# Two of the 64 key tiles of each attention unit exponentiated on VectorE instead of ScalarE

## The diff under test

In each of the units 1 to 14 the fourth whole group of the unit (`SIDE`) gives its last two tiles to VectorE. ScalarE exponentiates one tile of it. VectorE reads the other two from PSUM once, scaled by 1/512 of the softmax scale and bounded below, into float32 `y_side` (1,024 columns), evaluates a polynomial of degree four in it, squares it nine times and writes bfloat16 `p_side`. Scores of the group after next wait for that first read as well as for the exponential. The values products of the two tiles move to the unit's last values call. `side_exp(u)` stands in VectorE's program after the `h_step`s or the memory work of the unit and before its output copies. The three buffers lie where `wzu` is loaded, so this load moves from before the attention to the start of its last unit. The semaphore `sq_last` is merged into `sqf`.

```diff
--- before.py
+++ after.py
@@ -228,6 +228,14 @@
     NS = 64 * NU
     NG = -(-NS // GS)
     OTB = (2, 5)
+
+
+    SW = 2
+    SIDE = {-(-64 * u // GS) + 3: u for u in range(1, NU - 1)}
+    SIDE_POW = 9
+    y_side = B(156, [SW * 512], F32)
+    t_side = B(160, [SW * 512], F32)
+    p_side = B(164, [SW, 512], BF16)
 
 
     qmT = B(188, [4, 1024], BF16)
@@ -542,6 +550,8 @@
                 w.wait_ge(sg("kv_out"), 4 * K15 + 2 + g)
             else:
                 w.wait_ge(sg("exp"), g - NB + 1)
+                if g - NB in SIDE:
+                    w.wait_ge(sg("side"), 2 * SIDE[g - NB] - 1)
             if g == LATE_K:
                 k_tr(K15)
                 w.wait_ge(sg("k_cp"), NT)
@@ -553,15 +563,21 @@
         def values(g, u):
 
             hk = units[u][0] // 4
-            mine = [(i, n % 64) for i, n in enumerate(group(g)) if n // 64 == u]
+            mine = [(pp[g % 4][:, i], n % 64) for i, n in enumerate(group(g)) if n // 64 == u]
+            if g in SIDE:
+                mine = mine[:GS - SW]
+            if mine[-1][1] == 63 and 0 < u < NU - 1:
+                w.wait_ge(sg("side"), 2 * u)
+                first = GS * (-(-64 * u // GS) + 4) - SW - 64 * u
+                mine = [(p_side[:, i], first + i) for i in range(SW)] + mine
             for j in (3, 0, 1, 2):
                 if u == 0 and mine[0][1] == 0:
                     w.wait_ge(sg("q_scl"), 8)
                     w.wait_ge(sg("kv_out"), 4 * NT)
                 if mine[0][1] == 0:
                     w.wait_ge(sg("o_raw"), 2 * (u - 1) + (1 if j == 3 else 2))
-                for i, kt in mine:
-                    m = pe.matmul(psum[:, out_at(j):out_at(j) + 129], lhsT=pp[g % 4][:, i, j * 128:(j + 1) * 128],
+                for probs, kt in mine:
+                    m = pe.matmul(psum[:, out_at(j):out_at(j) + 129], lhsT=probs[:, j * 128:(j + 1) * 128],
                                   rhs=V[:, kt, 128 * hk:128 * hk + 129], start=(kt == 0 and j in (3, 0)), stop=kt == 63,
                                   skip_group_check=True)
                 if mine[-1][1] == 63 and j in (3, 2):
@@ -888,7 +904,7 @@
             if g is None:
                 return
             if u == 31:
-                w.wait_ge(sg("sq_last"), 1)
+                w.wait_ge(sg("sqf"), 32)
             else:
                 w.wait_ge(sg("sq_in"), sq_ops(u))
             mm(bank(6 + u // 16), ones, sq2[g % 2], g in (0, 4), u % 16 == 15).then_inc(sg("ssq"), 1)
@@ -1137,7 +1153,7 @@
 
         w.wait_ge(sg("q_mm"), 8)
         for g in range(NG):
-            n = len(group(g))
+            n = GS - SW if g in SIDE else len(group(g))
             w.wait_ge(sg("scores"), g + 1)
             ev(pp[g % 4][:, 0:n], bank(GS * (g % NB), n).rearrange("p (a b) -> p a b", b=512), AF.Exp, scale=SCALE).then_inc(sg("exp"), 1)
             if g == 0:
@@ -1229,7 +1245,7 @@
                 ev(sqf[u % 2], x_u, AF.Square).then_inc(sg("sqf"), 1)
             else:
                 w.wait_ge(sg("ssq"), 7)
-                ev(sq2[0], x_u, AF.Square).then_inc(sg("sq_last"), 1)
+                ev(sq2[0], x_u, AF.Square).then_inc(sg("sqf"), 1)
             if u == 18:
                 w.wait_ge(sg("ssq"), 4)
                 ev(r2a[0], bank(6), AF.Sqrt, scale=1.0 / D, bias=eps_col).then_inc(sg("r2a"), 1)
@@ -1470,6 +1486,32 @@
             dve.scalar_tensor_tensor(out=hT[:, 2 * q + c, t * 512:(t + 1) * 512], in0=xo[q % 2][:, c], scalar=g_mix[2 * q + c],
                                      in1=r_bc[t], op0=ALU.mult, op1=ALU.mult).then_inc(sg("h"), 1)
 
+        def side_exp(u):
+
+            g = -(-64 * u // GS) + 3
+            n = 2.0 ** SIDE_POW
+            w.wait_ge(sg("scores"), g + 1)
+            own()
+            dve.tensor_scalar(out=y_side, in0=psum[:, 512 * (GS * (g % NB + 1) - SW):512 * GS * (g % NB + 1)],
+                              scalar1=SCALE / n, scalar2=-128.0 / n, op0=ALU.mult, op1=ALU.max).then_inc(sg("side"), 1)
+            w.wait_ge(sg("side"), 2 * u - 1)
+            dve.tensor_scalar(out=t_side, in0=y_side, scalar1=1.0 / 24.0, scalar2=1.0 / 6.0, op0=ALU.mult,
+                              op1=ALU.add).then_inc(step.up(), 1)
+            own()
+            tt_(t_side, t_side, y_side, ALU.mult).then_inc(step.up(), 1)
+            for c in (0.5, 1.0):
+                own()
+                dve.scalar_tensor_tensor(out=t_side, in0=t_side, scalar=c, in1=y_side, op0=ALU.add,
+                                         op1=ALU.mult).then_inc(step.up(), 1)
+            own()
+            dve.tensor_scalar(out=t_side, in0=t_side, scalar1=1.0, scalar2=None, op0=ALU.add).then_inc(step.up(), 1)
+            for i in range(SIDE_POW - 1):
+                own()
+                tt_(t_side, t_side, t_side, ALU.mult).then_inc(step.up(), 1)
+            own()
+            w.wait_ge(sg("av"), 2 * u)
+            tt_(p_side.rearrange("p a b -> p (a b)"), t_side, t_side, ALU.mult).then_inc(sg("side"), 1)
+
         def out_copy(u, k):
 
             w.wait_ge(sg("av"), 2 * u + k + 1)
@@ -1532,6 +1574,8 @@
                 mem_gain(0)
             if u == 15:
                 mem_gain(1)
+            if 0 < u < NU - 1:
+                side_exp(u)
             out_copy(u, 0)
             out_copy(u, 1)
             out_norm(u)
@@ -2075,7 +2119,6 @@
             x_load(H)
         w.wait_ge(sg("kv_mm"), 4 * NT)
         load(wqm, wqm_d, sg("d_wqm"))
-        load(wzu, wzu_d, sg("d_wzu"))
         w.wait_ge(sg("k_ss"), 2 * NT)
         pool.tensor_scalar(out=k_ss, in0=k_ss, scalar1=1.0 / 128.0, scalar2=EPS, op0=ALU.mult, op1=ALU.add).then_inc(sg("k_pow"), 1)
         w.wait_ge(sg("k_pow"), 1)
@@ -2088,6 +2131,8 @@
         pool.tensor_scalar(out=mem_ms, in0=mem_ms, scalar1=EPS, scalar2=None, op0=ALU.add).then_inc(sg("p_eps"), 1)
         w.wait_ge(sg("p_eps"), 1)
         pool.tensor_tensor(out=mem_rs, in0=mem_ms, in1=m_half[:, 0:2], op=ALU.pow).then_inc(sg("mem_rs"), 1)
+        w.wait_ge(sg("av"), 2 * (NU - 1))
+        load(wzu, wzu_d, sg("d_wzu"))
         w.wait_ge(sg("scores"), NG)
         load(wmkv[:, 8:16], wmkv_d[:, 8:16, :], sg("d_wmkv"))
         for n in range(8):
```

## The program it belongs to

```python
h = rms_norm(x, norm_mix)
q, k, v, zg, qm, gate_logits = split(h @ w_in)
q = rope(rms_norm(q, q_norm)); k = rope(rms_norm(k, k_norm))

# branch A, 8192 keys for each query
s = einsum('bqgrd,bkgd->bgrqk', qblk * HEAD_DIM ** -0.5, k).astype(float32)
p = softmax(s, axis=-1).astype(v.dtype)
o = einsum('bgrqk,bkgd->bqgrd', p, v)
y_attn = o @ w_attn_o

# branch B uses the u half of zg, branch C the memory tokens
y_gmlp = chunked_gmlp(gelu(zg), ...) @ w_gmlp_o
y_mem = memory_attention(qm, mem_n, ...) @ w_mem_o
x = x + (g_a * y_attn + g_g * y_gmlp + g_m * y_mem) @ w_out
x = x + square(relu(rms_norm(x, norm_ffn) @ w_up)) @ w_down
```

## Where the time went without the edit

| | before |
|---|---|
| device time, three runs | 2246.78, 2324.1, 2601.94 us (median 2324.1) |
| the profiled execution's own time | 2243.03 us |
| its span, slowest core (all cores) | 2241.5 us (2229.0 to 2241.5) |
| busy: TensorE matmul / VectorE / ScalarE | 98% / 53% / 43% |
| the chain that ended last, share of ScalarE line L1018 | 18% |
| granted TensorE clock, mean | 0.996 |
| `wzu`, 2048 KB in SBUF, issue to landing | 28.8 us |
| each of the 16 `wp` blocks, 2048 KB, issue to landing (median) | 13.7 us |

### Its profile

The page is one execution under the profiler, slowest core; times in us unless marked ns, Lnnn a source line. Parts: engine busy times, 40 slices in busy tenths (PEclk is TensorE's granted clock), DMA queues, the critical chain, the costliest instruction groups (busy, mean ns, idle before and its releaser), DMA issues.

```text
span 2241.5 us, 37362 instructions; the slowest of 8 cores (2229.0 to 2241.5 us)
## 1 busy us (share of the span) xinstructions
PE 2196.3 (98%) x14393; PEld 1145.4 (51%) x14393; DVE 1178.1 (53%) x2007; ACT 961.8 (43%) x1174; POOL 69.9 (3%) x129
## 2 busy tenths in 40 slices
PE   6899999999999999999999999999999999999999
PEld 2455546777777764544444444444444444444444
DVE  2667675111111133556666653577665764765576
ACT  2666648999999962311111111234014204302410
POOL 1000000000000011000000000000000000000000
PEclk9999999999999999999999999999999999999999
DMA  9999805000102112443344347534754664565564
GB/s 187 185 192 198 171 1 115 23 28 30 29 20 77 39 39 48 93 87 76 76 94 94 76 114 187 132 99 110 187 132 99 158 176 95 117 167 140 103 180 140
DMA packets 33772, 241.60 MB, mean 108 GB/s; under 512 B 3648, under 2 KB 3904, under 8 KB 16320
## 3 DMA queue, kind: packets, MB, share of 16 engines
q0 software_dynamic: 13968, 153.26, 36.4%
q1 hardware_dynamic: 19632, 85.95, 11.1%
HBM read 368.34 MB, written 24.12 MB: 175 GB/s over the span
## 4 chain that ended last, share of the span: by engine, by line
PE 73%; ACT 19%; DMA 4%; DVE 2%; issue 2%; POOL 0%; DVEq 0%; SPq 0%; ACTq 0%; POOLq 0%
PE psum L950 33%; PE psum L401 27%; ACT arena L1018 18%; PE psum L810 11%; DVE arena L1299 2%; DMA arena<-xT_all 2%; DMA arena<-xT_own 1%; DMA arena<-wq 1%; PE psum L426 1%; PE psum L404 1%; PE psum L564 1%; POOL arena L2022 0%; DVE arena L1814 0%; DVE arena L1389 0%; DVEq L34 0%
## 5 line engine op out<-in xcount | busy, mean ns | idle before, releaser
L401 PE MATMUL psum<-arena 128*128 128x512 bf16 (+2 forms) x4297 | 984.9, 374 | 33.1 <-DMA arena<-xT_all 22.2
L1018 ACT ACTIVATE arena<-psum 128x1536 bf16<-128x1536 f32 (+3 forms) x570 | 600.6, 1187 | 874.9 <-PE psum L950 495.7
L950 PE MATMUL psum<-arena 128*128 128x512 bf16 x3472 | 750.6, 379 | 1.3 <-DVE arena L1299 1.3
L1299 DVE TENSOR_TENSOR arena<-arena 128x1024 bf16<-128x1024 bf16 (+7 forms) x1096 | 641.8, 627 | 62.3 <-PE psum L401 18.8
L401 PEld LDWEIGHTS psum<-arena 128*128 128x128 bf16 (+1 forms) x4297 | 390.6, 98 | 432.3 <-issue 52.1
L950 PEld LDWEIGHTS psum<-arena 128*128 128x128 bf16 x3472 | 338.9, 98 | 412.9 <-issue 5.2
L1299 DVE TENSOR_TENSOR arena<-arena,psum 128x512 f32<-128x512 f32 x462 | 316.7, 686 | 382.9 <-PE psum L950 185.5
L1018 ACT ACTIVATE arena<-arena 128x512 bf16<-128x512 f32 (+4 forms) x375 | 283.1, 764 | 282.3 <-DVE arena L1299 214.4
L564 PEld LDWEIGHTS psum<-arena 128*128 128x128 bf16 x4096 | 259.8, 97 | 81.9 <-issue 1.6
L564 PE MATMUL psum<-arena 128*128 128x129 bf16 x4096 | 288.7, 219 | 0.3 <-ACT arena L1018 0.3
L810 PE MATMUL psum<-arena 128*128 128x512 bf16 x1176 | 260.7, 379 | 0.8 <-DVE arena L1299 0.8
(11 more groups left out here) (56 smaller groups left out, 224.8 us busy)
## 6 DMA issues: line engine op xcount, KB each, us to landing
arena<-wp POOLq DMA_DIRECT2D x16, 2048.0 KB, 13.7
arena<-wup POOLq DMA_DIRECT2D x16, 2048.0 KB, 12.7
arena<-wdn POOLq DMA_DIRECT2D x16, 2048.0 KB, 16.6
arena<-xT_all POOLq DMA_DIRECT2D x30, 1024.0 KB, 12.6
outT<-arena SPq DMA_DIRECT2D x14, 1024.0 KB, 9.5
arena<-outT SPq DMA_DIRECT2D x12, 1024.0 KB, 19.0
arena<-hsum_d SPq DMA_DIRECT2D x9, 1024.0 KB, 7.1
arena<-wq SPq DMA_DIRECT2D x16, 512.0 KB, 13.6
```

The lines of the kernel that those rows point to most:

```text
L401: return pe.matmul(out, lhsT=lhsT, rhs=rhs, start=start, stop=stop)
L950: m = pe.matmul(bank(at), lhsT=a[:, k], rhs=b[:, k], start=start and k == ks[0], stop=k == 7, skip_group_check=True)
L1018: return act.activation(out=out, in_=in_, func=func, **kw)
L1299: return dve.tensor_tensor(out=out, in0=in0, in1=in1, op=op)
```

## Forecast, written ahead of the run

ScalarE was taken to set the attention's pace. About 5 us for units 1 to 11 and 14, plus about 3 us more each in 12 and 13, made 11 us: from 2246.8 to 2257 us, range 2237 to 2335.

## Measured

Change in run time: +1.0%.

| | before | after |
|---|---|---|
| device time, median of 6 runs | 2285.95 us (2245.37 to 2601.94) | 2270.35 us (2265.43 to 2274.29) |
| ratio after / before | | 1.0102, 95% interval 1.009 to 1.0114 |
| profiled execution: time, span of the slowest core | 2243.03, 2241.5 us | 2269.32, 2267.7 us |
| TensorE busy, share of the span | 98% | 97% |
| VectorE busy | 1178.1 us | 1418.7 us |

The kernel became 1.0% slower, about 23 us. The medians seem to say the opposite, because runs in which the cores of one die have a lower granted clock take longer, up to 2602 us here, and the ratio leaves them out.

What follows compares the result with a forecast made beforehand.

Steps and rivals of the forecast that it cites:

- the class of "within 2%": Whole kernel: time within 2% of before, chance 0.92; faster by over 2% had 0.03, slower by over 2% 0.05.
- late read: Unit's end in the attention: side tiles' PSUM read makes scores 0.7 us late, turning gain into 0.25 to 0.5 us loss.
- what a shorter exponential is worth: Attention, ScalarE setting the pace: two tiles taken from it are worth 0.89 us for each of 14 units, 12 at most.
- these moved matmuls: Unit's end in the attention: the eight values matmuls moved there add 0.1 to 0.2 us.
- Units 12 and 13: Attention: memory squares and their sum, 2.28 us each, stand ahead of the read; about 3 us more each.
- the arithmetic is free: VectorE behind the read: 14 polynomial operations, about 18 to 19 us with waits, end in time in a 28.4 us unit.
- the way to 2295 us: VectorE operations cost 1.5 us or more each; every unit's last values wait about 3 us; over 2% slower had 0.05.
- `wzu` landed: Load moved to the start of the attention's last unit: takes 13.7 to 28.8 us and has that unit to land in.

## Looking back

### Why the prediction missed

The prediction was 11 us slower, from 2246.8 to 2257 us (its sum gives 2257.8). It came out 1.0% or about 23 us slower, at 2270.35 us: inside the range of 2237 to 2335 us and the class of "within 2%", with the right sign, but twice the size.

**The main cause of the outcome.** TensorE waits for VectorE's late read of the side tiles from PSUM, and since TensorE has almost no slack in the attention, these waits go into the time: 15.2 of the 22.1 us. The read stands in VectorE's queue behind three `h_step`s (2.07 us) or, in two units, behind 5 us of work on the memory tokens. With the read alone moved ahead of that work, and the same arithmetic, the attention took 465.3 us instead of 482.6, and the kernel was 0.29% (interval 0.18 to 0.40) over before instead of 1.02%.

**The step that failed: what a shorter exponential is worth.** The prediction saw ScalarE full, 99.85 us of 100, took it for the limit, and put two tiles taken from it at their whole length, 0.89 us a unit. That gain it set against the late read, so that a wait of 0.7 us of TensorE cost only 0.25 to 0.5 us. ScalarE was full: in the kernel before its exponentials end 1.343 us apart, group after group (on one core 322 of 338 distances lie between 1.341 and 1.346 us). But TensorE needs nearly as long for a group, 1.33 us. The starts of its matmuls show both. In the kernel before, unit 3 on core 0, first early in the unit, then late:

```profile
446.05 0.81 PE L401 MATMUL psum<-arena 128*128 128x512 bf16 x3
...
446.69 0.84 PE L564 MATMUL psum<-arena 128*128 128x129 bf16 x12
447.38 0.81 PE L401 MATMUL psum<-arena 128*128 128x512 bf16 x3
448.02 0.84 PE L564 MATMUL psum<-arena 128*128 128x129 bf16 x12
448.70 0.81 PE L401 MATMUL psum<-arena 128*128 128x512 bf16 x3
```
```profile
464.74 0.81 PE L401 MATMUL psum<-arena 128*128 128x512 bf16 x3
...
466.09 0.81 PE L401 MATMUL psum<-arena 128*128 128x512 bf16 x3
...
467.43 0.81 PE L401 MATMUL psum<-arena 128*128 128x512 bf16 x3
```

Scores matmuls start 0.215 us apart and values matmuls 0.057 us. In the first lines these starts leave no gap: 1.33 us of matmuls, and the next scores at once. In the second lines TensorE follows ScalarE, from 464.74 to 467.43 twice 1.345 us, which is only about 0.015 us a group more. Over the whole attention 1,024 scores matmuls and 4,096 values matmuls at these distances make about 454 of the 460.5 us, so not even a ScalarE that cost nothing could have given 12 us. With the 14 exponentials cut to one tile and nothing put on VectorE, the kernel took 0.999 of the time before (interval 0.9979 to 1.0001) and the attention 460.0 us instead of 460.5. Of the gain that the prediction counted against the loss, 0.5 us was there.

**The late read: its size was about right.** The prediction had the read end 0.7 us after the scores that need its banks were due, in unit 5, and that unit lost 0.70 us; the units 1 to 10 lost 0.40 to 1.04 us, 7.2 us in sum. That it agrees to the digit is in part luck: counted from the unit's first output copy, the read ended at 5.45 us instead of 5.25, the scores were due at 4.90 instead of 4.55, and they started 0.14 us after the read's end. The read itself, estimated at 1.2 us from two smaller copies, took 1.22. Counted in full, the prediction's own 0.7 us over 12 units would have made 8 us of this.

**Missed: a second gap.** The values products of the side tiles move to the unit's end, so the short group leaves TensorE four matmuls (0.2 us) to fill the time until the next scores may start. That left 0.30 us idle in each of 12 units, 3.6 us. With the read moved first the gap stood in all 14 units, about 4.2 us, which is most of the 4.8 us by which that kernel's attention was still longer than before. The prediction had priced these moved matmuls at 0.1 to 0.2 us, and at the other place that they touch, the end of the unit, where TensorE's gaps fell instead, from 3.8 to 3.0 us over the whole attention. That the gap comes from the moved matmuls is read from the traces: in the kernel whose 14 exponentials were cut while all 12 values matmuls stayed in their place, it does not appear. No run put the matmuls back and left the rest of the change.

**Units 12 and 13: the mechanism was right, the size too small.** They were put at 3 us more each than the other units. TensorE waited 3.83 and 3.43 us there and then ran for some us at the lower clock: the granted clock was 0.61 in the 3 us behind the first of these waits, and scores matmuls started up to 0.427 us apart instead of 0.215. With the read moved first in these two units alone, 9.6 us came back, 4.8 for each: 7.3 us of waiting, about 2.9 us that came with the clock, less 0.6 us for the second gap, which then stood there too. The Trainium skill, in "TensorE: Matmul & The Clock Gate", section "Wait — 56ns, not 53.3ns?", gives a start-to-start of 426.7 ns at 1.2 GHz and 215.7 ns at 2.4 GHz for 512 columns. This trace agrees with both within 1 ns.

**Right: the arithmetic is free.** The read of the side tiles and the 14 operations behind it were to take about 20 us of a 28.4 us unit and end in time. In one unit they ran from 454.68 to 473.46, 18.8 us, and the output copies came at 481.12. With over 6 us to spare, even operations of 1.5 us each would have ended in time, so the way to 2295 us that the prediction named did not lead there from 1.5 us. With polynomial and squarings taken out, VectorE's busy time fell from 290.6 to 83.7 us of 410, and the time stayed: ratio 1.0093 (interval 1.0073 to 1.0114) beside 1.0102. Likewise `wzu` landed 13.8 us after its issue, 12 us before the attention ended, and the stretch behind the attention took 1421.2 us against 1421.7.

**The sum as measured.** On the core of the table of lost time, whose attention took 482.0 us against 460.5: late reads 15.2 us, the second gap 3.6, the lower clock 2.6, the boundaries between units 0.8 less, together 20.6 of 21.5 us. The lower clock took 2.6 to 4.6 us on the eight cores, which is most of what they differ by; the median of the cores is 22.1 us. The last us is spread over scores that start 0.01 to 0.025 us late, in 212 groups of this core instead of 142 before: groups in which TensorE follows ScalarE's 1.343 us, as in the second lines above.

### What to carry to other kernels

When two engines both show over 99%, ask how much less than the period the second one needs: add up the starts of a period's matmuls. Here they made 1.33 of 1.343 us, so work taken from ScalarE was worth 0.5 us in the whole attention and not 12, while the waits that the help brought were paid in full. A consumer that frees a double buffer belongs at the head of its engine's queue; 1.22 us of reading cost up to 1.04 us a unit, and 3.83 us where memory work stood ahead of it, only by its place, and moving it brought 17.4 us back. A long wait of TensorE can cost more than itself, since the granted clock may fall behind it.

### What was not expected of the hardware

On all eight cores the granted clock fell at the two waits of TensorE of 3.4 and 3.8 us, inside a stretch that was otherwise full of matmuls. Matmuls were at the full pace again 2.8 to 6.0 us after the wait's end; waits of 1.04 us left the clock at 1.00. VectorE's float32 tensor-scalar over 1,024 columns took 0.69 us from SBUF and 1.22 us from PSUM, and the two-input forms 1.23 us from SBUF. The Trainium skill, in "VectorE: DVE Perf Modes", section "The perf-mode tier table", gives float32 tensor-scalar from SBUF twice the rate of float32 tensor-tensor. Its part "Why PSUM operands drop a tier" caps float32 operands from PSUM at the single rate. The trace agrees with both, 0.69 us against 1.23 and 1.22. Thirteen such operations in each unit, 207 us in 410, slowed the matmuls beside them by nothing that the time shows: with them taken out the attention took 482.8 us instead of 482.6.
